# Moving the final residual sum of every second output tile onto TensorE and ScalarE

**Profiler page.** The page is one execution under the profiler, slowest core; times in us unless marked ns, Lnnn a source line. Parts: engine busy times, 40 slices in busy tenths (PEclk is TensorE's granted clock), DMA queues, the critical chain, the costliest instruction groups (busy, mean ns, idle before and its releaser), DMA issues.

```text
span 991.3 us, 14571 instructions
## 1 busy us (share of the span) xinstructions
PE 829.3 (84%) x4081; PEld 682.9 (69%) x4082; DVE 575.2 (58%) x679; ACT 393.0 (40%) x514; POOL 400.4 (40%) x355
## 2 busy tenths in 40 slices
PE   2399699999999799996348999999999999988830
PEld 1187488888788678885336787787787787766720
DVE  2767645657657744444765877565445445366707
ACT  1141201202102444452226877474544444456703
POOL 3055234344336413133024777453434244255526
PEclk9989799999999899998568999999999999999965
DMA  8645823423422511134827999977766576584347
GB/s 305 279 176 139 303 66 80 157 79 104 126 71 72 174 43 64 66 130 180 326 66 270 342 368 359 340 292 283 232 211 225 193 224 212 204 302 117 102 109 283
DMA packets 53081, 190.18 MB, mean 192 GB/s; under 512 B 18089, under 2 KB 18729, under 8 KB 37425
## 3 DMA queue, kind: packets, MB, share of 16 engines
q1 hardware_dynamic: 45602, 169.51, 47.6%
q0 software_dynamic: 6400, 20.11, 8.7%
q10 hardware_dynamic: 1040, 0.07, 0.1%
HBM read 168.60 MB, written 24.22 MB: 195 GB/s over the span
## 4 chain that ended last, share of the span: by engine, by line
PE 61%; DMA 14%; DVE 10%; issue 5%; POOL 4%; ACT 2%; SPq 2%; POOLq 1%; DVEq 0%; ACTq 0%
PE ps L1827 7%; DMA raw_gu<-in_w_up 6%; PE ps L1791 5%; PE ps L1793 5%; PE ps L1792 5%; PE ps L1884 3%; PE ps L2001 3%; PE ps L1886 3%; PE ps L1885 3%; PE ps L1977 3%; PE ps L2002 3%; PE ps L2003 3%; PE ps L1982 3%; PE ps L1981 3%; PE ps L1979 3%
## 5 line engine op out<-in xcount | busy, mean ns | idle before, releaser
L1068 ACT ACTIVATE pr_hi<-raw_gu 128x1024 fp32r (+1 forms) x128 | 132.2, 1057 | 85.1 <-PE ps L1982 51.9
L704 POOL TENSOR_TENSOR mx<-taps,eye 128x640 f32<-128x640 f32 x64 | 103.5, 1642 | 135.7 <-PE ps L1827 135.5
L1479 DVE TENSOR_TENSOR pr_lo<-raw_gu,pr_hi 128x1024 fp32r<-128x1024 f32 x96 | 115.6, 1245 | 60.1 <-ACT pr_hi L1068 58.5
L783 POOL TENSOR_TENSOR pr_lo<-raw_gu,pr_hi 128x1024 fp32r<-128x1024 f32 x32 | 82.8, 2587 | 114.2 <-ACT pr_hi L1068 107.5
L1791 PE MATMUL ps<-wi_hi,sp_hi 128*128 128x512 f32 x256 | 104.6, 409 | 11.0 <-DVE wi_lo L1209 8.6
L1476 DVE TENSOR_TENSOR pr_lo<-raw_d,pr_hi 128x1024 fp32r<-128x1024 f32 x48 | 71.2, 1516 | 59.9 <-ACT pr_hi L1062 59.9
L1793 PE MATMUL ps<-wi_hi,sp_lo 128*128 128x512 f32 x256 | 101.7, 397 | 0.0
L1792 PE MATMUL ps<-wi_lo,sp_hi 128*128 128x512 f32 x256 | 101.5, 396 | 0.0
L1062 ACT ACTIVATE pr_hi<-raw_d 128x1024 fp32r (+1 forms) x64 | 67.2, 1061 | 65.4 <-PE ps L1982 64.2
L1977 PE MATMUL ps<-pr_hi,xt_hi 128*128 128x512 f32 x176 | 72.0, 409 | 18.9 <-POOL pr_lo L783 10.3
L2001 PE MATMUL ps<-pr_hi,het_hi 128*128 128x512 f32 x176 | 73.2, 416 | 13.6 <-issue 5.3
(11 more groups left out here) (226 smaller groups left out, 1677.3 us busy)
## 6 DMA issues: line engine op xcount, KB each, us to landing
raw_d<-in_w_down SPq DMA_DIRECT2D x32, 1024.0 KB, 7.1
raw_gu<-in_w_gate SPq DMA_DIRECT2D x32, 1024.0 KB, 6.6
raw_gu<-in_w_up SPq DMA_DIRECT2D x32, 1024.0 KB, 7.0
ada_stage<-in_w_ada SPq DMA_DIRECT2D x64, 256.0 KB, 2.7
stage<-in_w_in SPq DMA_DIRECT2D x8, 1024.0 KB, 7.3
ada_first<-in_w_ada SPq DMA_DIRECT2D x3, 2048.0 KB, 15.3
xv<-in_x SPq DMA_DIRECT2D x4, 1024.0 KB, 16.1
f_rows<-zrow SPq DMA_DIRECT2D x8, 512.0 KB, 4.7
```

The costliest lines, as they stand in the source:

```text
L704: pool.tensor_tensor(mx[:, n % MSLOTS, :, :].rearrange("p d (i c) -> p d i c", i=NT), taps[:, q % 2, g, :].rearrange("p (d i) -> p d i", d ...
L1068: act.activation(pr_hi[:, slot_, :].rearrange("p (g n) -> p g n", g=2), raw_gu[:, bass.ds(q, 1), :, k, :].rearrange("p o g n -> p (o g) n" ...
L1479: dve.tensor_tensor(pr_lo[:, slot_, :].rearrange("p (g n) -> p g n", g=2), raw_gu[:, bass.ds(q, 1), :, k, :].rearrange("p o g n -> p (o g) ...
```

**Starting point.**

| | us |
|---|---|
| median of 3 runs | 992.56 (990.86 to 993.32) |
| the profiled execution, timed as a whole | 993.02 |
| its span in the trace | 991.3 |

**Task.**

```python
def grouped_moe(h, router_w, router_b, w_gate, w_up, w_down):
    ...
    out = jnp.zeros_like(h)
    for e in range(N_EXPERTS):
        he = jax.nn.silu(h @ w_gate[e]) * (h @ w_up[e])
        out = out + combine[:, e:e + 1] * (he @ w_down[e])
    return out

def reference(...):
    ...
        x = x + ga1 * rmsnorm(y, g_mix_post[i])
        tokens = modulate(x, g_ffn_pre[i], sh2, sc2).reshape(B * S, D)
        f = grouped_moe(tokens, router_w, router_b, w_gate[i], w_up[i], w_down[i])
        x = x + ga2 * rmsnorm(f[:B * S].reshape(B, S, D), g_ffn_post[i])
    return x
```

**Modification.** In the tail, tiles 0, 2, 4 and 6 no longer get the residual from VectorE. TensorE multiplies an identity matrix with the two halves of the tile of `x1` into two PSUM banks (`residual`), and later, once VectorE has made the gained tile of `f_all`, adds an identity product of that on top (`add_ffn`). ScalarE copies the two banks back into `x1` (`summed_out`), between its squares. Tiles 1, 3, 5 and 7 keep VectorE's add. The identity products are plain fp32, 512 columns each. The residual products of tiles 0 and 2 stand in TensorE's order ahead of the last expert's down matrix, that of tile 4 behind it, that of tile 6 behind the reads of banks 4 and 5. SyncE stores the tiles in the same order as before, and now waits for ScalarE's and VectorE's tiles in turn.

```diff
--- before.py
+++ after.py
@@ -374,6 +374,8 @@
         rf_done = sem("rf_done")
         fg_done = sem("fg_done")
         o_done = sem("o_done")
+        turned_sum = sem("turned_sum")
+        oa_done = sem("oa_done")
         stored = sem("stored")
 
         block = ctx.enter_context(nc.Block())
@@ -402,6 +404,7 @@
         CV = (5, 6)
         MODB = 7
         DN, TR = 4, 6
+        SUM_BANK = (0, 2, 6, 4)
         PZ, PY, PH, PR = 0, 2, 4, 6
 
         x_t = x.rearrange("b (a i) d -> (b a) i d", i=NT)
@@ -640,9 +643,11 @@
             for j, ts in enumerate(F_LOADS):
                 sp.dma_start(f_all[:, ts, :], f_in[:, ts, :]).then_inc(fl[j], 16)
             out_t = out.rearrange("b (a i) d -> (b a) i d", i=NT)
-            for i in range(NT):
-                sp.wait_ge(o_done, i + 1)
+            for i in range(0, NT, 2):
+                sp.wait_ge(oa_done, i // 2 + 1)
                 sp.dma_start(out_t[:, i, :], x1[:, i, :]).then_inc(stored, 16)
+                sp.wait_ge(o_done, i // 2 + 1)
+                sp.dma_start(out_t[:, i + 1, :], x1[:, i + 1, :]).then_inc(stored, 16)
             sp.wait_ge(h2_stored[0], ONE_DMA + 16 * (NT // 2))
             sp.wait_ge(h2_stored[1], ONE_DMA + 16 * (NT // 2))
             sp.wait_ge(stored, 16 * NT)
@@ -1173,12 +1178,22 @@
             with act.Else():
                 y_0(0, w.c, last_st, last_st)
 
+            def summed_out(i):
+
+                b0 = SUM_BANK[i // 2]
+                act.wait_ge(turned_sum, i // 2 + 1)
+                act.activation(x1[:, i, :], ps[:, b0:b0 + 2, :].rearrange("p b n -> p (b n)"),
+                               ACT.Copy).then_inc(oa_done, 1)
+
             for i in range(NT):
                 act.wait_ge(fl[min(i, 2) if i < 4 else 3], 16)
                 if i > 0:
                     act.wait_ge(sqf_done, i)
                 act.activation(junk3[:, :], f_all[:, i, :], ACT.Square, scale=D ** -0.5,
                                accum_out=sf[:, 0, i:i + 1]).then_inc(sqf_done, 1)
+                if i >= 3 and i % 2 == 1:
+                    summed_out(i - 3)
+            summed_out(NT - 2)
 
 
         @block.vector
@@ -1741,8 +1756,9 @@
                 dve.wait_ge(rf_done, i + 1)
                 dve.scalar_tensor_tensor(out=f_all[:, i, :], in0=f_all[:, i, :], scalar=sf[:, 2, i:i + 1], in1=g3[:, :],
                                          op0=ALU.mult, op1=ALU.mult).then_inc(fg_done, 1)
-                dve.wait_ge(fg_done, i + 1)
-                dve.tensor_tensor(x1[:, i, :], x1[:, i, :], f_all[:, i, :], ALU.add).then_inc(o_done, 1)
+                if i % 2 == 1:
+                    dve.wait_ge(fg_done, i + 1)
+                    dve.tensor_tensor(x1[:, i, :], x1[:, i, :], f_all[:, i, :], ALU.add).then_inc(o_done, 1)
 
 
         @block.tensor
@@ -2080,12 +2096,36 @@
                     pe.wait_ge(tables, 1)
                 pe.wait_ge(tables, 1)
             w = Step(pe, last_st)
+
+            def residual(j):
+
+                for h in range(2):
+                    pe.matmul(ps[:, SUM_BANK[j] + h, :], ident[:, :], x1[:, 2 * j, 512 * h:512 * h + 512],
+                              start=True, stop=False, skip_group_check=True)
+
+            def add_ffn(j):
+
+                pe.wait_ge(fg_done, 2 * j + 1)
+                for h in range(2):
+                    last = pe.matmul(ps[:, SUM_BANK[j] + h, :], ident[:, :], f_all[:, 2 * j, 512 * h:512 * h + 512],
+                                     start=False, stop=True, skip_group_check=True)
+                last.then_inc(turned_sum, 1)
+
+            pe.wait_ge(x1_done, NT)
+            residual(0)
+            residual(1)
             pe.wait_ge(hetl_done, w.cn)
             with pe.If(w.h > 0):
                 down_halves(3 * st, w.c)
                 down_tiles(1, 3 * st, w.c + 1, (0, 1, 2, 3))
             with pe.Else():
                 down_tiles(0, 3 * st, w.c, (0, 1, 2, 3))
+            residual(2)
+            pe.wait_ge(y0_done, ONE + w.cn)
+            pe.wait_ge(y1_done, ONE + w.cn)
+            residual(3)
+            for j in range(NT // 2):
+                add_ffn(j)
 
 
 # ---- launch: one core; inputs laid out for the program, output as the reference has it ----
```

**Estimate beforehand.** The prediction took the last down matrix, whose scatter the tail waits for, and the VectorE-paced tail to set the end: 992.6 - 2.9 - 0.5 = 989.2, shaded to 989.6 us, between 987.6 and 993.4 us.

**Effect.** Change in run time: +0.35%.

| | before, us | after, us | ratio after to before, 95% interval |
|---|---|---|---|
| first measurement | 992.72 (990.86 to 994.87, 8 runs) | 996.63 (992.39 to 998.39, 8 runs) | 1.0035 (1.0023 to 1.0048) |
| second measurement, one of the experiments below | 993.49 (989.15 to 995.88, 35 runs) | 994.70 (991.27 to 997.94, 12 runs) | 1.0015 (1.0001 to 1.0029) |

By the two intervals the change costs between 0.1 and 4.8 us, where a gain of 3 us was forecast. The two intervals meet between 1.0023 and 1.0029, which is a cost of 2.3 to 2.9 us. The profiled execution of the kernel after took 996.30 us, with a span of 994.6 us.

A forecast was written before the change was run, and what follows sets the result against it.

The forecast's parts named there:

- a small allowance: Whole kernel: the sum of 989.2 us was shaded to 989.6 us for the chance that the clock falls anyway.
- The length of a product: Identity products of 512 columns: 0.51 us each at full clock, 0.83 us at half; the four in front 2.1 us.
- Room in the idle stretch: Ahead of the last down matrix: the four products run inside TensorE's 4.82 us of idle time, nothing lost.
- its strongest way to a slower time: Last down matrix: new products start only at 944, push it back 2.1 us, and two stores cost more: 994.2 us.
- The clock: Last down matrix: products in front hold the clock at full, 15 times 0.19 us, so 2.9 us back.
- VectorE's share of the tail: Tail: four 1.22 us adds go, most not regained as GpSimd's factor paces; 1.3 us gained to tile 6's multiply.
- The last chain of the tail: End of the tail: tile 6's two products 2.0 us, copy 1.1 us; last two stores leave almost together, 0.8 us lost.

The follow-up runs named there:

- second measurement: The kernel after with its source unchanged, timed and profiled once more against the kernel before on the same chip: 994.70 us, ratio 1.0015 (1.0001 to 1.0029).

**Why the prediction was wrong.**

The forecast was a gain of 3 us: 2.9 us at the last down matrix and 0.5 us in the tail, less a small allowance. By its ratios the kernel came out slower, by 3.5 us in one measurement and 1.5 us in another.

**Main cause: the identity products in front of the last down matrix are over twice as long as was assumed (5.39 instead of 2.1 us), begin late, and so stand on the path.** In the kernel before, the last copy of the down result ends 14.4 us behind TensorE's last transposes; in the kernel after it ends 15.3 us behind them, in both profiles, where the forecast meant 11.5 us (14.4 - 2.9). With two products instead of four it ended at 13.2 us, with eight at 18.4 us, and the kernel with eight took 1.0067 (1.0046 to 1.0088) of the time before. With none in front but the whole tail changed, the kernel was level with before: 1.0005 (0.9991 to 1.0019).

The kernel with two products splits the miss at this place. Its front was 2.81 us long, near the 2.1 us assumed for four, and still it gained 1.2 us and not 2.9. So of the 3.8 us between forecast and measurement some 2.1 us (15.3 - 13.2) go to the length of the products, and most of the rest, 1.7 us, to their late start and to the clock, which did not stay at full.

The steps, one by one:

- **The length of a product: wrong, and the first step that failed.** The prediction took the row of a group of plain fp32 products, 8.2 us busy in 16 rows, as 16 products of 0.51 us (0.83 us at half clock), and so 2.1 us for four. But that group is 8 calls in the program (two halves for each of 4 quarters): every plain fp32 product stands as two rows. The four products in front were 8 rows and 5.39 us long at a mixed clock, and four more at full clock added 3.44 us, 0.86 us each. The Trainium skill (FP8 and Floating Point Precision, TensorE Precision Notes) has true fp32 as four passes through the array; the trace agrees in the time, with 0.86 us against 0.23 us for an fp32r product of as many columns.
- **Room in the idle stretch: wrong in the forecast.** TensorE stood idle for 4.82 us ahead of the down matrix, and the prediction put the products inside, with nothing lost. The first starts only 3.5 us into it (3.1 to 3.7 us in six profiles), although its data are long there; the chain names that time "issue". The prediction had named a late start, near the end of the idle time, as its strongest way to a slower time. So 1.3 us of room were left for work of 4.8 us, and the down matrix starts 3.5 us later.
- **The clock: right in kind, close in size.** Work in front did shorten the half-clock stretch, from 6.8 to 3.4 us, and the down matrix took 6.05 us instead of 8.60: 2.6 us back, where 2.9 us were forecast. But the clock did not stay at full, as the prediction had it: the stretch still came, 4.3 us behind the transposes, and lay on the identity products (granted clock 0.65 over them). Net of this place: 3.5 us lost, 2.6 us back, 0.9 us slower.
- **VectorE's share of the tail: right in kind, low in size.** The prediction had most of the four adds of 1.22 us not coming back, as GpSimd's factor would become the pace, and counted 1.3 us up to the multiply of tile 6. That multiply started 16.1 us behind the first square instead of 18.0, 1.9 us sooner, and VectorE's last add ended 2.6 us sooner (20.3 instead of 23.0 us). In another profile of the kernel after it ended 2.1 us sooner. Not all of it need be VectorE's: the transfer that brings tile 4 and those behind it landed 0.75 us sooner after the first square than before in the first profile, and 0.2 us later in the other. The pace was GpSimd's factor, as forecast: VectorE stands idle 0.44 us ahead of five of its eight multiplies, waiting for the power. That power took 1.49 us beside a multiply and ended 0.4 us behind it; it took 0.57 us while VectorE was idle. The Trainium skill (SBUF — State Buffer, SBUF: two separate sides) describes a port pair that GpSimd and a VectorE instruction with two inputs in SBUF hold in turn, each for a whole instruction; by that rule a short GpSimd operation waits for the multiply to end, and the trace agrees.
- **The last chain of the tail: too small, by the same misreading.** 2.0 us at half clock were taken for TensorE's add of tile 6, two products. Being four rows, it took 1.98 us at full clock, 3.14 us in the kernel after at a granted clock of 0.61, and 3.72 us at 0.53 in the other profile. ScalarE's copy then ends at 990.12, 1.3 us behind VectorE's last add (988.86). SyncE issues tile 6's store and, 0.38 us later, tile 7's, and the span ends 4.1 us behind that issue, against 3.1 us in the kernel before, where the last store left alone. 1.3, 0.4 and 1.0 us eat the 2.6 us: the tail is 26.1 us long before and after, and 27.2 us in the other profile of the kernel after. In five profiles with this tail its length went up and down with this add, from 24.9 us (add of 1.98 us) to 27.2 us (add of 3.72 us); without the add it is 22.9 to 23.5 us in all five. Giving tile 6 back to VectorE brought the kernel to 0.9995 (0.9980 to 1.0009) of before, 2.5 us under the kernel after by the medians, with a tail of 25.2 us.

What stays open is the size. The places that the change touches account for 1.1 us (52.1 to 53.2 us from the last transposes to the end) in one profile and 2.0 us (54.0) in another. The first pair of profiles also differs by 2.1 us ahead of the last transposes (939.25 against 941.39), where both programs do the same. In windows of that part, before and after:

```profile
600.00:700.00 100.00, 92.79 (x429) 75.77 (x428) 61.32 (x61) 58.76 (x65) 55.92 (x48) 1.00 0.87 304
...
900.00:939.20 39.20, 34.74 (x151) 27.97 (x149) 28.00 (x24) 27.11 (x29) 23.51 (x15) 0.96 0.43 123
```

```profile
600.00:700.00 100.00, 92.73 (x422) 75.63 (x422) 60.43 (x59) 57.60 (x63) 54.42 (x48) 0.98 0.84 300
...
900.00:939.20 39.20, 34.73 (x146) 27.99 (x144) 26.85 (x24) 26.52 (x29) 24.63 (x15) 0.91 0.45 131
```

The granted clock was 0.98 instead of 1.00 in the first stretch and 0.91 instead of 0.96 in the second, which may be the 2.1 us but isn't shown to be. A second profile of the same program after had its last transposes at 936.46, and over eight profiles that point lies between 936.3 and 941.4 us, with four of the six that have products in front ahead of the kernel before, so the 2.1 us are not a steady part of the change. Whether the change moves the upstream part on average wasn't settled; of the 3.5 us of the first measurement (2.3 to 4.8 by its interval), 1.5 to 2.4 us have no place in what was shown.

**What to carry to other kernels.**

Cost a plain fp32 product by the calls in the program, not by the rows of a group: here two rows and 0.86 us for 512 columns, nearly four times the 0.23 us of an fp32r product. An idle stretch whose releaser is "issue" is not free room, as most of it may lie ahead of the first instruction that you put in; measure where that instruction would start. When half of a paced series is moved to a second chain, look at which chain the last piece ends on: here the last tile but one, given back to VectorE, kept the last stores 2.5 us apart and took the add at half clock off the path.

**What the runs showed of the hardware.**

- Behind the loop over supertiles TensorE needed 3.1 to 3.7 us, in six profiles, to come to its next product, though nothing that the profile shows was missing.
- Four products in front halved the half-clock stretch that follows TensorE's idle time (6.8 to 3.4 us), and two or eight did the same (3.4 us each), but none of the fillings prevented it: it began 2.7 us behind the transposes in one profile and 4.0 to 4.3 us behind them in the others.
- The same program reached one and the same point at 936.5 us and at 941.4 us in two executions, with a granted clock of 0.95 and 0.91 from 900 to 936 us: the 4.9 us are more than the change is worth.
- With two stores of 512 KB issued 0.38 us apart, the span ended 4.0 to 4.1 us behind the second issue, in five profiles; with one some 2.5 us behind the one before it, it ended 3.1 us behind it in two profiles and 3.6 us in a third.
